# Two steps later for the pages' mask, maximum, exponentials and weights in the attention of a hybrid decoder step

## The chip, the cores and the metric

One Trainium2 chip; the kernel runs on its 8 cores at the same time. The metric is device time in microseconds (us) of the slowest core.

## What is computed

One inference step of one decoder layer, for a prompt of 512 tokens and for 8 samples of 4 tokens with a paged past of 2048. Each core takes 64 prompt tokens and one sample. The layer normalises, projects, runs three head groups, gates them and projects out:

```python
P = prepare(x, c, ...)                      # adaLN, RMS norm, one input projection
o_a = nsa_core(...)                         # A: compressed, selected and window attention, gated
o_c = dsa_core(...)                         # C: attention over the top keys of an indexer
o_b = pool_mix(...)                         # B: trailing means
y = finish(x, P['gate'], o_a, o_b, o_c, P['silu'], w_out)
```

What the change touches is the sample's selected branch of A, together with the sample's C heads. The compressed branch's weights are summed by blocks of 64 keys, 16 blocks are kept, and the softmax runs over the kept ones:

```python
p_slc = slc_importance(p_c.sum(axis=3), ns)
top_v, top_i = lax.top_k(score, min(SLC_TOP, ns))
s_s = jnp.einsum('bktgd,bktnsd->bktgns', qt, k_s) * scale + bias_s
p_s = masked_softmax(s_s, ok_s)
o_s = jnp.einsum('bktgm,bktmd->btkgd', p_s, v_s)
```

The kernel doesn't gather the kept blocks: it computes all 2052 scores and adds a large negative number to those of the blocks that are not kept.

## The kernel before

Each engine has its own program, written out by hand in the order in which the engine is to run it; semaphores tie them together. SyncE (SP) streams the weights as tiles of 1 MB through a ring of slots, in one fixed order; a slot is refilled when TensorE has released it (`w_used`). GpSimd's queue (POOL) gathers pages and stores outputs.

After the input projection comes the attention. The sample's page scores are in `sS` (another name for `wrk`): 48 rows (32 of A's heads and tokens, 16 of C's) by 2052 keys. The prompt's attention is six units of two heads each: units 0 to 3 of group A (three branches each: compressed, selected, window), units 4 and 5 of group C. Units use two score buffers `SP0` and `SP1` in turn. All engines run one software pipeline over `n` from 0 to 8, each with its own hand-written step:

- TensorE (lines 1026 to 1038): `qk(n)`, the scores of unit n; before it, for n = 0, 2, 4, `gate_sum(8 + n / 2)`, line 933, which sums the partial products of the adaLN gate out of `mpart`; `turn_p(n - 2)`, transposes of the weights (lines 972 to 975); in step 2 `block_sums`; `gate_part(n + 2)`, two tiles of the adaLN gate's weights (line 603); `pv(n - 3)`, the values (lines 985 to 992). In step 6 there is `gate_sum(11)` behind `turn_p(4)`.
- VectorE (lines 1745 to 1756): `scores(n)` adds the bias, finds the maxima and signals `q_s`; `norm(n - 1)` divides and signals `q_p`; `take_window(n - 2)` copies transposes (`q_td`); `gated(n - 3)` takes the product out of its bank (`q_m`, line 1689). Behind these, in some steps, a step of the sample from `sample_steps`: `compressed_weights` in step 1, `choose_blocks` in step 2, `page_weights` in step 4.
- ScalarE (lines 1354 to 1365): for n = 0, 2, 4, 6 `take_partial(8 + n / 2)` copies the adaLN gate's bank to `mpart` (line 1151), which `gate_sum` waits for; `exps(n)` waits for `q_s` of the unit (line 1340); `take_p(n - 2)` copies transposes (line 1347). In step 4 `take_partial(10)` comes ahead of `exps(4)`. At the head of step 3 stand the exponentials of the pages, line 1357, which wait for the second count of `un_s`.

Each engine takes its instructions in this order, so what waits holds up what is behind it. `scores(u)` for u of 2 or more waits for `turn_p(u - 2)`, as it writes the same `SP` buffer. `pv(u)` waits for `gated(u - 1)`, which frees the bank.

`choose_blocks` builds the blocks' mask `bmask`, scales the compressed and window weights (`un_p`), adds the mask to `sS` (line 1718), finds the maximum of `sS` by row (line 1719), negates it and signals `un_s` (line 1720). ScalarE's line 1357 takes the exponentials in place, with their sum, and signals `un_e`. `page_weights` (lines 1722 to 1727) divides by the sum. Behind the loop TensorE transposes `sW`, `sC` and, after a second count of `un_p`, `sS` (lines 1044 to 1053), takes the values and starts the output projection, lines 1089 to 1130, 16 tiles of weights, two of them in side buffers. SP's queue waits for `q_s` at 6 (line 468) ahead of the second side tile.

Of the kernel before, what the change touches and what calls it, by code (L numbers as in the profile page):

```python
# [177 lines left out]
def build(nc, I, O):  # L178
    order = stream_order()
    with ExitStack() as ctx:  # L180
# [209 lines left out]
        def bc(ap, n):  # L390
            return ap.unsqueeze(2).broadcast_to([ap.shape[0], ap.shape[1], n])
# [742 lines left out]
        def _(act):  # L1134
# [12 lines left out]
            def take_partial(i, b):  # L1147
                act.wait_ge(w_used, used("ada", ADA_CHUNKS[i], 3))
                if i:
                    act.wait_ge(ad_ps, i)  # L1150
                act.copy(mpart[:, 0:512], b[:, :]).then_inc(ad_ev, 1)  # L1151
# [156 lines left out]
            for j, blk in enumerate(KV_BLOCKS):  # L1308
# [11 lines left out]
                if blk in NORMED:  # L1320
                    n = NORMED.index(blk)
# [13 lines left out]
            def exps(u):  # L1335
                s, a = SP_[u % 2], 16 * (u % 4)
                act.wait_ge(q_s, u + 1)
                parts = ((1024, NCP, 0), (0, T, 1), (512, T, 2)) if unit(u)[0] == "A" else ((0, T, 1),)
                for off, n, r in parts:
                    last = A(s[:, off:off + n], s[:, off:off + n], ACT.Exp, bias=as_[:, a + 3 + r:a + 4 + r], accum_out=as_[:, a + 6 + r:a + 7 + r])  # L1340
                last.then_inc(q_e, 1)

            def take_p(u):
                act.wait_ge(q_t, u + 1)
                if u >= 2:
                    act.wait_ge(q_o, u - 1)
                act.copy(PTP[u % 2][:, 0:T], bank[3][:, :]).then_inc(q_ta, 1)

            def first_exps():
                act.wait_ge(un_s, 1)  # L1350
                A(sC[:, 0:NCS], sC[:, 0:NCS], ACT.Exp, bias=us[0:32, 4:5], accum_out=us[0:32, 8:9])
                A(sW[:, :], sW[:, :], ACT.Exp, bias=us[0:32, 5:6], accum_out=us[0:32, 9:10]).then_inc(un_e, 1)

            for n in range(NU + 3):
                if n == 3:
                    act.wait_ge(un_s, 2)
                    A(sS[:, 0:LS], sS[:, 0:LS], ACT.Exp, bias=us[:, 6:7], accum_out=us[:, 10:11]).then_inc(un_e, 1)
                if n in (0, 2, 4, 6):
                    take_partial(8 + n // 2, bank[7])
                if n == 0:  # L1360
                    first_exps()
                if n < NU:
                    exps(n)
                if 0 <= n - 2 < NU:
                    take_p(n - 2)
# [25 lines left out]
        def _(v):  # L1391
# [3 lines left out]
            def link(ins):  # L1395

                ins.then_inc(dve, 1)
                linked[0] += 1
                v.wait_ge(dve, linked[0])
# [297 lines left out]
            def choose_blocks():  # L1697

                v.wait_ge(im_ps, 1)
                v.wait_ge(sp_ok, 1)  # L1700
                link(V.memset(imp[:, :], 0.0))
                V.tensor_copy(imp[:, 1:1 + NCS], bank[6][0:32, 0:NCS]).then_inc(im_rd, 1)
                v.wait_ge(im_rd, 1)
                at = [imp[:, k:k + 4 * (NSB - 1) + 1:4] for k in range(5)]
                t = imp[:, 136:136 + NSB]
                link(V.tensor_tensor(t, at[1], at[2], ALU.add))
                link(V.tensor_tensor(t, t, at[3], ALU.add))
                link(V.scalar_tensor_tensor(out=t, in0=t, scalar=2.0, in1=at[0], op0=ALU.mult, op1=ALU.add))
                link(V.tensor_tensor(t, t, at[4], ALU.add))
                link(V.tensor_tensor(t, t, con[0:32, K_FB:K_FB + NSB], ALU.max))  # L1710
                for _ in range(TOPB // 8):
                    link(V.max(us[0:32, 24:32], t))
                    link(V.match_replace(t, us[0:32, 24:32], t, MARK))
                link(V.tensor_scalar(bmask[:, 0:NSB], t, MARK, NEG, ALU.not_equal, ALU.mult))
                V.tensor_scalar(sC[:, 0:NCS], sC[:, 0:NCS], gateS[:, 0:1], None, ALU.mult)
                V.tensor_scalar(sW[:, :], sW[:, :], us[0:32, 13:14], gateS[:, 2:3], ALU.mult, ALU.mult).then_inc(un_p, 1)
                s3 = sS[0:32, 0:PAST].rearrange("p (n s) -> p n s", s=64)
                link(V.tensor_tensor(s3, s3, bc(bmask[:, 0:32], 64), ALU.add))
                link(V.tensor_reduce(us[:, 2:3], sS[:, 0:LS], AX.X, ALU.max))
                V.tensor_scalar(us[:, 6:7], us[:, 2:3], -1.0, None, ALU.mult).then_inc(un_s, 1)  # L1720

# [20 lines left out]
            link(V.tensor_reduce(us[0:32, 1:2], sW[:, :], AX.X, ALU.max))  # L1742
            V.tensor_scalar(us[0:32, 4:6], us[0:32, 0:2], -1.0, None, ALU.mult).then_inc(un_s, 1)

            sample_steps = {1: compressed_weights, 2: choose_blocks, 4: page_weights}
            for n in range(NU + 3):
                if n < NU:
                    scores(n)
# [152 lines left out]
```

## Time and profile before

| | us |
|---|---|
| median of 3 runs | 709.53 (707.09 to 748.97) |
| the profiled execution, whole | 716.29 |
| its span, core 7 (slowest) | 714.3 |
| spans of the eight cores | 689.5 to 714.3 |

### The profile page before, as it was taken

What the parts mean: (1) busy time and instruction counts of PE and PEld (TensorE: products, weight loads), DVE (VectorE), ACT (ScalarE), POOL (GpSimd) and SP (SyncE); (2) the same over time, 40 slices, a digit from 0 to 9 for tenths busy, and PEclk for the clock granted to TensorE, in tenths of its full rate; (3) what the DMA queues carried; (4) which work ended last, traced back from release to release, by engine and by line L of the source; (5) the groups of instructions that cost most, each with busy time, mean ns of one, the idle gap of its engine ahead of it and who ended that gap; (6) DMA issues with size and microseconds to landing.
All of it is one profiled execution on the core that took longest, in us unless ns stands there. A gap on an engine that the chain in (4) does not pass through costs nothing.

```text
span 714.3 us, 8131 instructions; the slowest of 8 cores (689.5 to 714.3 us)
## 1 busy us (share of the span) xinstructions
PE 628.8 (88%) x3462; PEld 378.6 (53%) x3462; DVE 325.4 (46%) x500; ACT 95.5 (13%) x214; POOL 80.7 (11%) x110
## 2 busy tenths in 40 slices
PE   3095597898899999998989999999899998699996
PEld 0074465453369865482828884664746644367221
DVE  1241071011020239999495896798541214851122
ACT  1031110000003111010101121110001112321000
POOL 5400071000050300000012140102000000000000
PEclk9999697787788889999999999999999998889998
DMA  8899989979999735559497557385473669954672
GB/s 245 230 295 340 315 240 318 340 251 331 334 326 151 130 101 121 136 161 265 150 286 221 174 181 250 122 245 156 164 252 113 228 223 311 323 182 172 236 276 108
DMA packets 25899, 160.79 MB, mean 225 GB/s; under 512 B 4557, under 2 KB 4733, under 8 KB 9047
## 3 DMA queue, kind: packets, MB, share of 16 engines
q1 hardware_dynamic: 19296, 135.94, 58.5%
q0 software_dynamic: 5680, 23.10, 13.2%
q10 hardware_dynamic: 888, 1.25, 0.7%
q8 instruction: 27, 0.44, 0.3%
q14 instruction: 8, 0.07, 0.1%
HBM read 158.93 MB, written 4.17 MB: 228 GB/s over the span
## 4 chain that ended last, share of the span: by engine, by line
PE 70%; DMA 20%; DVE 5%; POOL 2%; issue 2%; ACT 1%; SPq 0%; DVEq 0%
PE bank L922 25%; DMA ring<-in_stream 18%; PE bank L650 8%; PE bank L603 4%; PE bank L882 3%; PE bank L1092 3%; PE bank L875 2%; POOL raw L493 2%; PE bank L1098 2%; PE bank L902 2%; PE bank L663 2%; PE bank L888 2%; DVE wkp L1524 1%; PE bank L710 1%; DVE st L1523 1%
## 5 line engine op out<-in xcount | busy, mean ns | idle before, releaser
L922 PE MATMUL bank<-hT,ring 128*128 128x258 f32 x832 | 198.1, 392 | 4.7 <-DMA ring<-in_stream 4.7
L922 PEld LDWEIGHTS bank<-hT,ring 128*128 128x128 f32 x832 | 158.9, 195 | 42.6 <-DMA ring<-in_stream 9.9
L650 PE MATMUL bank<-xt,ring 128*128 128x256 f32 x256 | 66.9, 427 | 7.9 <-DMA ring<-in_stream 7.9
L1541 DVE MAX8 st<-wrk 16x8 f32<-16x2052 f32 x32 | 73.2, 2288 | 1.1
L1542 DVE MATCH_REPLACE8 wrk<-st,wrk 16x2052 f32<-16x2052 f32 x32 | 72.6, 2270 | 0.0
L603 PE MATMUL bank<-ring,cpad 128*32 128x512 f32 x384 | 57.2, 684 | 17.0 <-DMA ring<-in_stream 16.9
L650 PEld LDWEIGHTS bank<-xt,ring 128*128 128x128 f32 x256 | 54.9, 217 | 22.8 <-DMA ring<-in_stream 12.7
L882 PE MATMUL bank<-ring,hT 128*64 128x512 f32 x224 | 53.1, 603 | 4.5 <-DMA ring<-in_stream 4.5
L1422 DVE TENSOR_TENSOR modT<-bank,vec 128x8 f32<-128x8 f32 x8 | 1.0, 161 | 83.5 <-PE bank L615 83.5
L882 PEld LDWEIGHTS bank<-ring,hT 128*64 128x64 f32 x224 | 14.0, 136 | 39.6 <-issue 33.4
L603 PEld LDWEIGHTS bank<-ring,cpad 128*32 128x32 f32 x384 | 9.3, 113 | 42.0 <-DMA ring<-in_stream 26.2
L493 POOL DMA_INDIRECT rest<-in_pool_rest,idx x16 | 15.3, 956 | 115.5 <-ACT sq L1151 87.6
L888 PE MATMUL bank<-ring,hT 128*4 128x512 f32 x224 | 26.8, 592 | 0.7 <-DMA ring<-in_stream 0.7
L1494 DVE RECIPROCAL rs<-rs 128x516 f32<-128x516 f32 x5 | 16.9, 3378 | 22.9 <-issue 12.6
L1092 PE MATMUL bank<-ring,siluT 128*64 128x512 f32 x112 | 26.2, 600 | 1.2 <-DMA ring<-in_stream 0.7
L1151 ACT COPY sq<-bank 128x512 f32<-128x512 f32 x12 | 7.0, 584 | 128.9 <-PE bank L603 128.9
L663 PE MATMUL bank<-hT,wf 128*128 128x258 f32 x64 | 22.9, 492 | 0.0
L1567 DVE TENSOR_SCALAR et<-et 128x272 f32<-128x272 f32 x4 | 1.2, 302 | 42.9 <-ACT et L1283 42.9
L493 POOL DMA_INDIRECT kidx<-in_pool_kidx,idx x16 | 15.4, 965 | 39.1 <-PE bank L650 35.1
L645 PE MATMUL bank<-zero,con 128*128 128x257 f32 x8 | 3.2, 533 | 17.9 <-DVE xt L1427 16.6
L663 PEld LDWEIGHTS bank<-hT,wf 128*128 128x128 f32 x64 | 13.5, 235 | 10.0 <-issue 8.4
L1450 DVE TENSOR_TENSOR b1e<-bank,vec 128x1 f32<-128x1 f32 x4 | 0.6, 153 | 37.3 <-PE bank L650 37.3
(362 smaller groups left out, 672.0 us busy)
## 6 DMA issues: line engine op xcount, KB each, us to landing
ring<-in_stream SPq DMA_DIRECT2D x123, 1024.0 KB, 9.6
hT<-in_xT SPq DMA_DIRECT2D x4, 1032.0 KB, 12.8
wf<-in_w_first POOLq DMA_DIRECT2D x1, 3808.0 KB, 21.4
aside<-in_stream SPq DMA_DIRECT2D x2, 1024.0 KB, 11.0
bias_repeated<-bias_rows POOLq DMA_DIRECT2D x1, 1728.0 KB, 25.4
bias<-bias_repeated POOLq DMA_DIRECT2D x12, 128.0 KB, 10.6
out_win_old<-in_win_rows POOLq DMA_DIRECT2D x1, 1016.0 KB, 10.0
xres<-in_x_own POOLq DMA_DIRECT2D x1, 544.0 KB, 5.7
```

Source lines behind the costliest of these rows:

```text
L493: pool.indirect_dma_start(out=out, out_offset=None, in_=table, in_offset=bass.IndirectOffsetOnAxis(ap=idx[:, i:i + 1], axis=0)).then_inc(s ...
L603: last = mm(b[r:r + 32, 0:512], cpad[:, 32 * k:32 * k + 32], w[:, x * 512:(x + 1) * 512], start=(q == 0), stop=(q == 3), tile_position=(0, r))
L650: last = mm(bank[4 + hb][:, p:p + 256], w[:, x * 256 + hb * P:x * 256 + (hb + 1) * P], xt4[:, kv, s, 2 * p:2 * p + 256], start=False, stop ...
L663: last = mm(bank[2 + f][:, 0:HALF], wf[:, F_CK + k * P:F_CK + (k + 1) * P], hT3[:, k, halves[f]], start=(k == 0), stop=(k == KD - 1))
L875: last = mm(bank[6][32 * q:32 * q + NCP, 0:256], cmp3[:, q, tap:tap + 16 * (NCP - 1) + 1:16], w[:, (q // 2) * 1024 + x * 256:(q // 2) * 10 ...
L882: last = mm(bank[2][r:r + NQ, 0:512], hT3[:, k, OWN0:T], w[:, x * 512:(x + 1) * 512], start=(k < 2), stop=(k >= KD - 2), tile_position=(0, r))
L888: last = mm(bank[3][r:r + DT, 0:512], hT3[:, k, T:TT], w[:, x * 512:(x + 1) * 512], start=(q == 0), stop=(q == 3), tile_position=(0, r))
L922: last = mm(bank[b0 + f][:, 0:HALF], w[:, k * P:(k + 1) * P], hT3[:, k, halves[f]], start=(k == 0), stop=(k == KD - 1))
L1092: last = mm(bank[2 + n % 2][r:r + NQ, 0:512], mix3[:, k, 0:NQ], w[:, x * 512:(x + 1) * 512], start=(k < 2), stop=(k >= KD - 2), tile_posit ...
L1494: link(V.reciprocal(rs[:, :], rs[:, :]))
L1541: link(V.max(st[32:48, 56:64], wrk[32:48, 0:LS]))
L1542: link(V.match_replace(wrk[32:48, 0:LS], st[32:48, 56:64], wrk[32:48, 0:LS], MARK))
```

## The change

`choose_blocks` ends with the weights of the compressed and window branches. The mask's addition to `sS` becomes `mask_blocks`, in VectorE's step 3; the maximum and its negative become `page_maximum`, in step 4. ScalarE's exponentials of the pages move from the head of step 3 to the head of step 5, and `page_weights` from VectorE's step 4 to its step 6. The sample's steps stand behind `scores`, `norm`, `take_window` and `gated` of the same step, as before. TensorE's, SyncE's and GpSimd's programs are as they were.

```diff
@@ ScalarE
             for n in range(NU + 3):
-                if n == 3:
+                if n == 5:
                     act.wait_ge(un_s, 2)
                     A(sS[:, 0:LS], sS[:, 0:LS], ACT.Exp, bias=us[:, 6:7], accum_out=us[:, 10:11]).then_inc(un_e, 1)
                 if n in (0, 2, 4, 6):
@@ VectorE
                 link(V.tensor_scalar(bmask[:, 0:NSB], t, MARK, NEG, ALU.not_equal, ALU.mult))
                 V.tensor_scalar(sC[:, 0:NCS], sC[:, 0:NCS], gateS[:, 0:1], None, ALU.mult)
                 V.tensor_scalar(sW[:, :], sW[:, :], us[0:32, 13:14], gateS[:, 2:3], ALU.mult, ALU.mult).then_inc(un_p, 1)
+
+            def mask_blocks():
                 s3 = sS[0:32, 0:PAST].rearrange("p (n s) -> p n s", s=64)
                 link(V.tensor_tensor(s3, s3, bc(bmask[:, 0:32], 64), ALU.add))
+
+            def page_maximum():
                 link(V.tensor_reduce(us[:, 2:3], sS[:, 0:LS], AX.X, ALU.max))
                 V.tensor_scalar(us[:, 6:7], us[:, 2:3], -1.0, None, ALU.mult).then_inc(un_s, 1)
 
@@
-            sample_steps = {1: compressed_weights, 2: choose_blocks, 4: page_weights}
+            sample_steps = {1: compressed_weights, 2: choose_blocks, 3: mask_blocks, 4: page_maximum, 6: page_weights}
             for n in range(NU + 3):
```

`link` makes VectorE wait for the end of the instruction in it.

## Rows read from the trace of the kernel before

**Rows 1.** Part 1 of the page: busy us, share of the span, instructions.

```profile
PE 628.8 (88%) x3462; PEld 378.6 (53%) x3462; DVE 325.4 (46%) x500; ACT 95.5 (13%) x214; POOL 80.7 (11%) x110
```

**Rows 2.** Waits, 560 to 714 us: who for whom, us in total, times, longest.

```profile
PE bank L933 <- ACT sq L1151: 9.8, 2, 7.8
...
PE bank L1092 <- DMA ring<-in_stream: 0.7, 1, 0.7
...
ACT wrk L1357 <- DVE us L1720: 8.4, 1, 8.4
```

**Rows 3.** Chain of work that ended last, in time: start, us, what.

```profile
618.41 2.29 DVE us L1719
...
620.91 1.64 ACT wrk L1357
```

**Rows 4.** Timeline, DVE: start, us, line, operation, count [idle before <-releaser].

```profile
616.10 2.27 DVE L1718 TENSOR_TENSOR wrk<-wrk,bmask 32x2048 f32<-32x2048 f32 x1
...
620.84 0.19 DVE L1402 CUSTOM_DVE_ANT_0 SP<-bank,biasC 128x31 f32<-128x31 f32 x1
...
622.30 0.17 DVE L1657 TENSOR_SCALAR as__143<-as__143 128x3 f32<-128x3 f32 x1
...
631.60 0.69 DVE L1659 TENSOR_TENSOR SP<-bank,bias 128x512 f32<-128x512 f32 x1 [6.61 <-PE bank L975]
...
635.88 0.29 DVE L1689 TENSOR_TENSOR siluT<-bank,siluT 128x128 f32<-128x128 f32 x1 [0.33 <-PE bank L989]
...
636.09 0.13 DVE L1724 TENSOR_SCALAR us<-us 48x1 f32<-48x1 f32 x1
...
637.88 0.67 DVE L1659 TENSOR_TENSOR SP<-bank,bias 128x512 f32<-128x512 f32 x1
...
645.59 0.29 DVE L1689 TENSOR_TENSOR siluT<-bank,siluT 128x128 f32<-128x128 f32 x1 [2.55 <-PE bank L989]
...
647.19 0.29 DVE L1689 TENSOR_TENSOR siluT<-bank,siluT 128x128 f32<-128x128 f32 x1 [1.31 <-PE bank L992]
```

**Rows 5.** Timeline, ACT, the same columns.

```profile
622.91 0.31 ACT L1340 ACTIVATE SP<-SP,as__143 128x31 f32<-128x31 f32 x1
...
625.10 0.58 ACT L1151 COPY sq<-bank 128x512 f32<-128x512 f32 x1
...
639.51 0.72 ACT L1340 ACTIVATE SP<-SP,as__143 128x512 f32<-128x512 f32 x1 [4.97 <-DVE as__143 L1661]
...
640.70 0.59 ACT L1151 COPY sq<-bank 128x512 f32<-128x512 f32 x1
```

**Rows 6.** Timeline, PE, the same columns, core 7.

```profile
617.00 1.06 PE L989 MATMUL bank<-PTP,vnat 128*128 128x128 f32 x8
...
625.82 1.84 PE L933 MATMUL bank<-con,sq 128*128 128x2 f32 x8 [7.76 <-ACT sq L1151]
...
631.42 2.02 PE L603 MATMUL bank<-ring,cpad 128*32 128x512 f32 x16
...
642.20 0.95 PE L933 MATMUL bank<-con,sq 128*128 128x2 f32 x8
...
647.63 1.13 PE L992 MATMUL bank<-PTP,vnat 128*128 128x128 f32 x8 [0.47 <-DVE siluT L1689]
```

**Rows 7.** PE by stretch (granted clock: PEclk); timelines, cores 7, 1, 6, 0.

```profile
626.00:632.00 6.00, 6.00 (x27) 4.13 (x31) 0.40 (x1) 0.00 (x0) 0.00 (x0) 0.53 0.04 15
...
601.05 1.84 PE L933 MATMUL bank<-con,sq 128*128 128x2 f32 x8 [2.05 <-ACT sq L1151]
...
582.61 1.02 PE L933 MATMUL bank<-con,sq 128*128 128x2 f32 x8 [1.82 <-ACT sq L1151]
...
594.69 1.02 PE L933 MATMUL bank<-con,sq 128*128 128x2 f32 x8 [2.28 <-ACT sq L1151]
...
617.56 1.84 PE L933 MATMUL bank<-con,sq 128*128 128x2 f32 x8 [7.74 <-ACT sq L1151]
```

**Rows 8.** Timeline, PE, first matmul of the output projection.

```profile
659.69 1.94 PE L1092 MATMUL bank<-ring,siluT 128*64 128x512 f32 x8 [0.43 <-DVE siluT L1771]
```

## The prediction

> **What bounds the kernel now.** Read the busy shares first, then the waits of the last 150 us, then the chain of waits, then the engines' timelines. TensorE is busy for 88% of the span [rows 1], so the end moves only where TensorE stands still or runs at the low clock. In the last 150 us there is one such place of size: line 933 (`gate_sum`) waited for ScalarE's copy on line 1151 twice, 9.8 us in all, and 7.8 of that in one piece [rows 2]. TensorE's waits for the weight stream in the output projection come to 0.7 us there [rows 2].
>
> The chain of waits shows what the 7.8 us are made of [rows 3]: on VectorE the mask of the pages and then their maximum (line 1719, 2.29 us), then on ScalarE the exponentials of the pages (line 1357), then, on ScalarE's timeline, those of unit 3 (line 1340, from 622.91) and two copies, the second of which (line 1151, 625.10) TensorE waits for [rows 5]. The timelines say why this is an order of queues and not of data. The last matmuls of `pv(0)` end at 617.00 + 1.06 = 618.06, and `gate_sum(10)` starts at 625.82 [rows 6]. `gate_sum(10)` needs only the copy of a bank that TensorE itself had filled long before; that copy opens ScalarE's step 4 and stands behind the pages' exponentials, `exps(3)` and `take_p(1)` of step 3. ScalarE waited 8.4 us in front of the first of these, for VectorE's line 1720 [rows 2].
>
> **The change, part by part.** I count in the profiled execution (span 714.3, whole time 716.29 us) and mark each shift against it. No instruction is added or dropped: the mask, the maximum and its negative, the exponentials and the weights are the same five operations on the same tiles, and no DMA moves. SP's queue has one wait on this stretch, for `q_s` at 6, ahead of the second side tile; its producer is covered under the third part.
>
> *What leaves step 2 of VectorE and step 3 of ScalarE.* `scores(3)` starts at 620.84; the mask started at 616.10 and needs nothing that `scores(3)` doesn't have. So `scores(3)` can start 4.74 us earlier: 2.31 for the mask and 2.43 for the maximum with its negation [rows 3, 4]. Its last instruction then goes from 622.30 to 617.56 and ends 0.17 later, at 617.73 [rows 4]. ScalarE now has nothing ahead of `exps(3)`, so that starts at about 617.75, where it started at 622.91 behind the pages' exponentials [rows 5]. From there to `gate_sum(10)` the order is unchanged, 625.82 - 622.91 = 2.91 us [rows 5, 6]: `gate_sum(10)` starts at 620.66 and not at 625.82, **5.16 us earlier**. That is more than the 4.74, since the exponentials go from ScalarE's queue as well, and less than the whole 6.7 us of the three operations (4.74 + 2.00), since `exps(3)` then waits for `scores(3)`.
>
> *The mask in step 3.* It stands behind `gated(0)` and in front of `scores(4)`. VectorE's free stretch before `scores(4)` was 6.61 us, from 624.99 to 631.60 [rows 4], since `scores(4)` waits for the transposes of unit 2. That stretch begins 4.74 us earlier in the changed kernel, at 620.25, and the mask ends at 622.56; the transposes end 5.16 earlier, at 626.44. So the mask costs **nothing**, hidden by TensorE's `gate_sum(10)`, `qk(4)` and `turn_p(2)` with 3.9 us to spare. If this cover were gone, it would cost its 2.31 us.
>
> *The maximum in step 4, the exponentials in step 5.* Here the weights of the pages (lines 1724 to 1727) go and the maximum comes, both between `gated(1)` and `scores(5)`: 637.88 - 636.09 = 1.79 us out [rows 4], 2.43 in, so `scores(5)` is 0.64 later. ScalarE's exponentials begin 2.50 us after the maximum (620.91 - 618.41, [rows 3, 5]), in the old times at 636.09 + 2.50 = 638.59, and hold ScalarE for 2.00 us (620.91 to 622.91 [rows 5]) until 640.59. `exps(5)` started at 639.51, so what is behind it comes 1.08 us later: `take_partial(11)` at 641.78 and not 640.70 [rows 5]. `gate_sum` starts 0.72 us after such a copy starts (625.82 - 625.10 [rows 5, 6]), so `gate_sum(11)` at 642.50, where it was 642.20 [rows 6]: **0.30 us later**. Behind the waiting exponentials stand `exps(5)`, `take_p(3)` and this copy; `take_p(3)` feeds `turn_p(4)`, which comes inside the same 0.3. SP's wait for `q_s` at 6 shifts by 0.64 later and 5.16 earlier, so the second side tile is asked for earlier than before.
>
> *The weights in step 6.* They come to stand between `gated(3)` and `gated(4)`. `gated(3)` started at 645.59 and now at 645.89; 0.21 us on (as 636.09 - 635.88, the start of `gated(1)` to that of the weights, [rows 4]) the weights start, and 1.79 later `gated(4)` can, at 647.89 instead of 647.19 [rows 4]. `pv(5)` waited for `gated(4)` already [rows 6], so it is **0.70 us later**, which includes the 0.30. The last transposes of the pages need the weights and come after `pv(5)`, so nothing else waits.
>
> *The sum.* 5.16 - 0.70 = 4.46, say **4.5 us** out of every core's attention. The output projection starts at 655.2 and not at 659.69 [rows 8] and then takes what it took; the projection follows TensorE's own release of the ring's slots. All eight cores show the same wait, 7.74 us on core 0 [rows 7] to 7.76 on core 7 [rows 6], so the slowest core moves like core 7. The profiled execution would go from 716.3 to 711.8; it is 6.8 us over the median of the runs shown, which goes from 709.53 to **705.1**.
>
> *The clock, which the sum leaves as it was.* From 626 to 632 us the granted clock is 0.53 [rows 7]: across TensorE's wait it fell to the lower of its two levels (1.2 of 2.4 GHz), and `gate_sum(10)` to `turn_p(2)` ran there, 631.42 - 625.82 = 5.60 us [rows 6]. At the upper level that work takes half, 2.80. The wait that remains is 620.66 - 618.06 = 2.6 us. The nearest rows are those of the earlier wait for the same copy: on core 1 it was 1.82 us and on core 6 2.28, and `gate_sum(9)` ran in 1.02 us, at the upper level; on core 7 it was 2.05 us, and the same eight matmuls took 1.84, at the lower [rows 7]. Of the eight cores five kept the clock there, between those two waits, and three lost it. With 2.6 us I take the loss as the somewhat likelier, so a change of nothing here; the other bound is a further 2.8 us.
>
> The Trainium skill ("TensorE: Matmul & The Clock Gate", "HAM oscillation") says that a kernel whose matmuls are parted by waits pays for the throttle's return in every round. By that rule the shortened wait is still a wait and the 5.6 us stay slow, as in the sum; without it the time would be 2.8 us less. The trace has both outcomes for the nearest wait, so it does not settle the rule here.
>
> **The rivals.** *The clock holds.* All of the above, and the 5.60 us shrink to 2.80: the gain is 4.46 + 2.80 = 7.3 us, 702.3. For it: five cores of eight kept the clock across 1.82 to 2.28 us. Against it: 2.6 is longer, and three lost it. The mask stays hidden even so (it ends at 622.56, the transposes at 626.44 - 2.80 = 623.64).
>
> *The gain doesn't reach the end.* The attention is shorter, but the output projection then stands and waits for the stream: all 4.5 us given back, 709.5. For it: core 7 has waits for the stream in that stage. Against it: they come to 0.7 us [rows 2], and the first projection tiles are asked for by TensorE's own progress, so their requests come earlier by the same amount.
>
> *The moved work loses its cover (the other side).* Place: VectorE's queue in front of `scores(4)` and `scores(5)`, and ScalarE's in front of `exps(5)`. If all of it were bare there, the path would carry 2.31 + 2.43 + 2.00 and the weights' 1.79 in their new place, 8.5 us, against 5.16 won: 3.4 us slower, 712.9. It decides from the point where more than 5.16 of the 8.5 are bare. For it: in steps 5 to 8 VectorE and TensorE run close together. Against it: the 6.61 us before `scores(4)`; without the mask only 6.2 us are left to be bare, and 1.08 of them already showed only 0.3.
>
> **How the numbers follow.** The forecast as summed 0.50, the clock holds 0.33, the gain doesn't reach the end 0.12, the cover is lost 0.05. The likeliest gives 705.1 us; its own range is 702 to 708, as the undisturbed times shown lie some us apart (707.09, 709.53). For 8 in 10 the range takes in the clock's case with the same 3 us below it (702.3 - 3 = 699) and the case of no gain with 2 us above (711.5); what it leaves out is most of the last rival and the tails. 2% of 709.5 is 14 us, about what a measurement of this kernel can tell from no change; no case gets there, so within 2% has 0.94, and 0.03 each is left for faster and slower.
>
> **What would show it.** TensorE's wait before `gate_sum(10)` of 2.6 us, from 7.8; VectorE's `scores(3)` straight behind line 1716's product; the mask followed by an idle stretch before `scores(4)`; `gate_sum(11)` and `pv(5)` with waits some 0.3 to 0.7 us longer; the granted clock just behind `gate_sum(10)` tells the first two cases apart; from `gate_sum(10)`'s predecessor `pv(0)` to the first projection matmul 41.6 us before (659.69 - 618.06) and 37.2 after, or 34.4. I am wrong if a new wait over 1 us stands in steps 4 to 8, or if the projection's waits for the stream grow past their 0.7 us.

## The result and the profile after

The changed kernel takes 0.9924 of the time before, with a 95% interval of 0.99 to 0.9949: on 710.72 us, the median of the 19 runs of the kernel before, that is 5.4 us less (3.6 to 7.1). The median of the 19 runs after is 705.11 us. In a second measurement (run g below) the ratio was 0.9943 (0.9913 to 0.9972). By the measure of 2% it is no difference; by the interval it is faster. Ratios are taken over undisturbed runs only, as in some executions one die runs at a lower clock; where that befell a profiled execution, only the other die's cores are read here.

The profiled execution after spans 702.2 us, and its slowest core is core 1. Its times from the start can't be set against those of before, as the cores reach the attention at different times (the sample's scores begin at 557 to 573 us, by core). So I read one stretch that holds all that the change touches: from the end of `pv(0)` to the first matmul of the output projection, 41.6 us on core 7 before (659.69 - 618.06, [rows 6, 8]). The waits, 550 to 702 us, core 1 (who for whom, us in total, times, longest; the 4.9 us are 2.3 ahead of `gate_sum(9)` and 2.6 ahead of `gate_sum(10)`), against [rows 2]:

```profile
PE bank L933 <- ACT sq L1151: 4.9, 2, 2.6
...
PE bank L992 <- DVE siluT L1689: 0.9, 1, 0.9
...
ACT wrk L1357 <- DVE us L1724: 4.1, 1, 4.1
...
DVE SP L1659 <- PE bank L975: 2.8, 1, 2.8
```

The long wait for the copy went from 7.8 to 2.6 us; the wait of `pv(5)` for `gated(4)` went from 0.5 to 0.9. TensorE's timeline, core 1, against [rows 6, 8] (start, us, line, operation, count, idle before and releaser):

```profile
611.62 1.06 PE L989 MATMUL bank<-PTP,vnat 128*128 128x128 f32 x8
615.27 1.02 PE L933 MATMUL bank<-con,sq 128*128 128x2 f32 x8 [2.59 <-ACT sq L1151]
...
619.63 2.09 PE L603 MATMUL bank<-ring,cpad 128*32 128x512 f32 x16
...
630.68 1.02 PE L933 MATMUL bank<-con,sq 128*128 128x2 f32 x8
...
636.56 1.13 PE L992 MATMUL bank<-PTP,vnat 128*128 128x128 f32 x8 [0.86 <-DVE siluT L1689]
...
648.62 1.94 PE L1092 MATMUL bank<-ring,siluT 128*64 128x512 f32 x8 [0.43 <-DVE siluT L1775]
```

VectorE's timeline, core 1, against [rows 4]:

```profile
610.26 0.53 DVE L1716 TENSOR_SCALAR sW<-sW,us,gateS 32x516 f32<-32x516 f32 x1
610.71 0.17 DVE L1402 CUSTOM_DVE_ANT_0 SP<-bank,biasC 128x31 f32<-128x31 f32 x1
...
612.15 0.17 DVE L1657 TENSOR_SCALAR as__143<-as__143 128x3 f32<-128x3 f32 x1
...
614.77 2.27 DVE L1720 TENSOR_TENSOR wrk<-wrk,bmask 32x2048 f32<-32x2048 f32 x1
619.83 0.69 DVE L1659 TENSOR_TENSOR SP<-bank,bias 128x512 f32<-128x512 f32 x1 [2.79 <-PE bank L975]
...
624.36 2.27 DVE L1723 TENSOR_REDUCE us<-wrk 48x1 f32<-48x2052 f32 x1
...
626.74 0.69 DVE L1659 TENSOR_TENSOR SP<-bank,bias 128x512 f32<-128x512 f32 x1
...
634.34 0.14 DVE L1728 TENSOR_SCALAR us<-us 48x1 f32<-48x1 f32 x1
...
636.14 0.28 DVE L1689 TENSOR_TENSOR siluT<-bank,siluT 128x128 f32<-128x128 f32 x1
```

`scores(3)` stands straight behind line 1716. The mask (now line 1720) is followed by 2.79 us in which VectorE waits for TensorE: it is hidden. The maximum (1723) has no idle time behind it: `scores(5)` follows at once. The weights (1728) stand right ahead of `gated(4)`, which TensorE waits for. ScalarE's timeline, core 1, against [rows 5]:

```profile
612.35 0.32 ACT L1340 ACTIVATE SP<-SP,as__143 128x31 f32<-128x31 f32 x1 [5.24 <-DVE as__143 L1657]
...
614.55 0.57 ACT L1151 COPY sq<-bank 128x512 f32<-128x512 f32 x1
...
626.84 2.01 ACT L1357 ACTIVATE wrk<-wrk,us 48x2052 f32<-48x2052 f32 x1 [4.08 <-DVE us L1724]
...
628.85 0.71 ACT L1340 ACTIVATE SP<-SP,as__143 128x512 f32<-128x512 f32 x1
...
630.02 0.58 ACT L1151 COPY sq<-bank 128x512 f32<-128x512 f32 x1
```

**The clock.** The eight cores split. On six `gate_sum(10)` took 1.66 to 1.84 us, at or near the lower level; on cores 0 and 1 it took 1.18 and 1.02, and the clock fell just behind it. TensorE of core 7, then the granted clock (the third number from the right) of stretches of core 7 and of core 1 (615 to 617 us holds `gate_sum(10)`, 617 to 619 what follows):

```profile
597.38 1.84 PE L933 MATMUL bank<-con,sq 128*128 128x2 f32 x8 [2.60 <-ACT sq L1151]
...
602.98 2.42 PE L603 MATMUL bank<-ring,cpad 128*32 128x512 f32 x16
```

```profile
595.00:597.00 2.00, 0.00 (x0) 0.00 (x0) 2.00 (x7) 2.00 (x6) 0.00 (x0) 1.00 0.97 410
597.00:599.00 2.00, 1.62 (x8) 1.65 (x8) 2.00 (x1) 0.23 (x1) 0.00 (x0) 0.55 1.01 426
```

```profile
615.00:617.00 2.00, 1.73 (x10) 1.42 (x11) 2.00 (x1) 0.12 (x1) 0.00 (x0) 0.90 1.04 426
617.00:619.00 2.00, 2.00 (x8) 1.39 (x7) 0.04 (x1) 0.00 (x0) 0.00 (x0) 0.50 1.01 356
```

The table has the stretch in its parts, in us, read from TensorE's timeline of all eight cores, for both kernels and for the runs e1 to f3, which are told below (`gp(6)` is `gate_part(6)`; in brackets single cores that stand apart, in the last column the 95% interval; of e4 cores 4 to 7, of g cores 0 to 3).

| kernel | wait for the copy | `gate_sum(10)` to `gp(6)` | `gp(6)` to `gate_sum(11)` | from there to the projection | whole: `pv(0)` to the projection | time, ratio to before |
|---|---|---|---|---|---|---|
| before | 7.75 | 5.4 to 5.6 | 10.7 to 10.9 | 17.5 (19.2) | 41.3 to 41.8 (43.2) | 1 |
| changed | 2.60 | 5.4 to 5.6; two cores 4.4, 4.6 | 11.4 to 11.7; 10.9, 11.1 | 17.9 (19.6) | 37.5 to 37.6 (39.3); 35.9, 36.0 | 0.9924 (0.99 to 0.9949) |
| g, the same | 2.6 | 4.0 to 4.6 | 10.9 to 11.4 | 17.9 | 35.9 to 36.0 | 0.9943 (0.9913 to 0.9972) |
| e1 | 7.0 to 7.4 | 5.5 to 5.6 | 10.7 to 11.2 | 17.9 (19.6) | 41.2 to 42.0 (43.5) | 1.0061 (0.9979 to 1.0142) |
| e2 | 11.7 to 11.8 | 5.2 to 5.6 | 10.7 to 11.0 | 17.5 (19.2) | 45.2 to 45.8 (47.3) | 1.0049 (0.9993 to 1.0104) |
| e3 | 2.60 | five 4.3 to 4.6; three 5.6 | 10.7 to 11.0; 11.2 to 11.3 | 17.5 | 35.3; 36.9 to 37.0 | 0.9945 (0.9894 to 0.9995) |
| e4 | 0 | 3.4 | 11.6 | two 17.9; two 21.1, 21.2 | 32.7; 35.9, 36.0 | 0.9919 (0.9858 to 0.9979) |
| e5 | 0 | six 2.8; two 3.4 | 11.4 to 12.0 | five 17.9; three 18.9 to 21.1 | 31.9 to 32.5; 33.2 to 36.4 | 0.986 (0.9692 to 1.0027) |
| e6 | 2.5, filled | 2.93 | 10.9 | four 17.9; four 19.6 to 21.1 | 34.3; 35.9 to 37.5 | 0.9896 (0.9779 to 1.0013) |
| e7 | 2.60 | 5.2 to 5.5 (4.5) | 11.6 to 11.9 (10.9) | 17.9 | 37.6 (36.0) | 0.9951 (0.9902 to 1.0001) |
| e8 | 2.6 | 4.0 to 5.6 | 13.2 to 14.2 | 19.5 to 20.8 | 41.1 to 41.6 (39.8) | none |
| f1 | 2.60 | four 4.6; four 5.3 to 5.6 | 10.9; 11.4 to 11.8 | 17.55 | 35.6; 37.2 | 0.9946 (0.9901 to 0.9991) |
| f2 | 0 | six 2.8 to 2.9; two 3.4 | 11.4 to 12.1 | six 17.5; 18.8, 19.2 | 31.5 to 32.8; 33.4, 33.6 | 0.9809 (0.9759 to 0.9859) |
| f3 | 0 | 2.83 | 11.4 to 12.0 | 17.6 | 31.7 to 32.3 | 0.9849 (0.98 to 0.9898) |

The mean of the eight cores' whole goes from 41.75 us to 37.37, 4.4 less. The projection itself is as long as it was, 47.1 us to the last sum on seven of eight cores, before and after; on the eighth it has one wait for the stream, of 0.72 us before and 0.59 after.

### The profile page after: what moved, and what is told of

Same layout as the page of the kernel before. It is cut to its first block, busy times and chain, and to the rows that moved or that the text cites. A ratio compares the mean times of both kernels' runs of the same rounds, so it can differ in the third digit from the quotient of the medians.

```text
span 702.2 us, 8131 instructions; the slowest of 8 cores (685.9 to 702.2 us)
## 1 busy us (share of the span) xinstructions
PE 627.9 (89%) x3462; PEld 375.2 (53%) x3462; DVE 325.3 (46%) x500; ACT 95.1 (14%) x214; POOL 81.0 (12%) x110
## 4 chain that ended last, share of the span: by engine, by line
PE 72%; DMA 17%; DVE 5%; issue 2%; POOL 2%; ACT 1%; SPq 0%; DVEq 0%
PE bank L922 25%; DMA ring<-in_stream 15%; PE bank L650 9%; PE bank L882 5%; PE bank L603 5%; PE bank L1092 4%; PE bank L888 3%; PE bank L1098 2%; PE bank L875 2%; POOL raw L493 2%; PE bank L902 2%; DVE wkp L1524 1%; DVE st L1523 1%; PE bank L663 1%; PE bank L710 1%
## 5 line engine op out<-in xcount | busy, mean ns | idle before, releaser
L922 PE MATMUL bank<-hT,ring 128*128 128x258 f32 x832 | 193.8, 386 | 3.5 <-DMA ring<-in_stream 3.5
L922 PEld LDWEIGHTS bank<-hT,ring 128*128 128x128 f32 x832 | 156.0, 191 | 39.6 <-DMA ring<-in_stream 9.4
L603 PE MATMUL bank<-ring,cpad 128*32 128x512 f32 x384 | 61.7, 705 | 16.9 <-DMA ring<-in_stream 12.1
L650 PE MATMUL bank<-xt,ring 128*128 128x256 f32 x256 | 71.4, 449 | 5.9 <-DMA ring<-in_stream 5.9
L650 PEld LDWEIGHTS bank<-xt,ring 128*128 128x128 f32 x256 | 58.1, 229 | 23.0 <-DMA ring<-in_stream 9.9
L882 PEld LDWEIGHTS bank<-ring,hT 128*64 128x64 f32 x224 | 14.0, 136 | 36.9 <-issue 33.4
L1494 DVE RECIPROCAL rs<-rs 128x516 f32<-128x516 f32 x5 | 16.9, 3378 | 21.1 <-issue 12.6
L645 PE MATMUL bank<-zero,con 128*128 128x257 f32 x8 | 3.4, 563 | 17.9 <-DVE xt L1427 17.0
## 6 DMA issues: line engine op xcount, KB each, us to landing
wf<-in_w_first POOLq DMA_DIRECT2D x1, 3808.0 KB, 21.2
aside<-in_stream SPq DMA_DIRECT2D x2, 1024.0 KB, 11.7
bias<-bias_repeated POOLq DMA_DIRECT2D x12, 128.0 KB, 11.4
```

The source lines that it names most:

```text
L603: last = mm(b[r:r + 32, 0:512], cpad[:, 32 * k:32 * k + 32], w[:, x * 512:(x + 1) * 512], start=(q == 0), stop=(q == 3), tile_position=(0, r))
L650: last = mm(bank[4 + hb][:, p:p + 256], w[:, x * 256 + hb * P:x * 256 + (hb + 1) * P], xt4[:, kv, s, 2 * p:2 * p + 256], start=False, stop ...
L882: last = mm(bank[2][r:r + NQ, 0:512], hT3[:, k, OWN0:T], w[:, x * 512:(x + 1) * 512], start=(k < 2), stop=(k >= KD - 2), tile_position=(0, r))
L922: last = mm(bank[b0 + f][:, 0:HALF], w[:, k * P:(k + 1) * P], hT3[:, k, halves[f]], start=(k == 0), stop=(k == KD - 1))
L1494: link(V.reciprocal(rs[:, :], rs[:, :]))
```

## The experiments

The theory: TensorE waits ahead of `gate_sum(10)` for its turn in two queues, VectorE's (mask and maximum ahead of `scores(3)`) and ScalarE's (the pages' exponentials ahead of `exps(3)`), and both parts of the change are needed. The rivals: one queue alone; a wait for data; the clock; a gain that the day made.

**e1, ScalarE's part alone.** Diff against the changed kernel:

```diff
-            sample_steps = {1: compressed_weights, 2: choose_blocks, 3: mask_blocks, 4: page_maximum, 6: page_weights}
+            def choose_and_maximum():
+                choose_blocks()
+                mask_blocks()
+                page_maximum()
+            sample_steps = {1: compressed_weights, 2: choose_and_maximum, 6: page_weights}
```

> Mask and maximum stay in VectorE's step 2 as in the kernel before; only ScalarE's exponentials of the pages go to step 5 and the weights to step 6. My theory (two queues, VectorE's scores(3) is the later): exps(3) starts when scores(3) ends, at 622.50 in the times of before instead of 622.91, so TensorE's wait ahead of gate_sum(10) shrinks only from 7.75 to about 7.35 us, and from the end of pv(0) to the first matmul of the output projection it is about 41.6 us (before 41.75, changed 37.5). Time about that of before, 710.5. Rival (the exponentials in ScalarE's queue are what holds the copy): 2.0 us off that wait, time 708.7.

Measured, TensorE of core 1:

```profile
617.88 1.84 PE L933 MATMUL bank<-con,sq 128*128 128x2 f32 x8 [7.36 <-ACT sq L1151]
```

The wait shrinks by 0.4 us, as expected, and the whole stays at 41.2 to 42.0. Taking the exponentials away from ScalarE's queue takes 0.4 us off the wait by itself, and the time shows no gain.

**e2, VectorE's part alone.** Mask and maximum in step 3, exponentials at the head of ScalarE's step 3, as before:

```diff
-                if n == 5:
+                if n == 3:
                     act.wait_ge(un_s, 2)
...
-            sample_steps = {... 3: mask_blocks, 4: page_maximum, 6: page_weights}
+            def mask_and_maximum():
+                mask_blocks()
+                page_maximum()
+            sample_steps = {... 3: mask_and_maximum, 4: page_weights}
```

> Mask and maximum both go to VectorE's step 3, behind gated(0); ScalarE's exponentials stay at the head of step 3 and the weights in step 4. My theory: scores(3) is 4.74 us earlier, but ScalarE waits for a maximum that now ends at about 625.0 and begins exps(3) at 627.06 instead of 622.91. TensorE's wait ahead of gate_sum(10) grows from 7.75 to 11.9 us, pv(0) to the projection from 41.75 to about 45.9, time some 4.2 us over before, 714.9. Rival (VectorE's queue alone holds the chain): 4.7 us faster than before, 706.

Measured, TensorE of core 4:

```profile
614.51 1.83 PE L933 MATMUL bank<-con,sq 128*128 128x2 f32 x8 [11.80 <-ACT sq L1151]
```

The wait grows by 4.05 us and the whole by about 3.8; the time tends the same way, though its interval reaches just below 1. So neither part gives the gain alone, and this one makes the wait longer.

**e3, one step later instead of two.** Mask and maximum in step 3, exponentials in ScalarE's step 4 behind the copy, weights in step 4:

```diff
-                if n == 5:
-                    act.wait_ge(un_s, 2)
-                    A(sS[:, 0:LS], ...)
                 if n in (0, 2, 4, 6):
                     take_partial(8 + n // 2, bank[7])
                 if n == 0:
                     first_exps()
+                if n == 4:
+                    act.wait_ge(un_s, 2)
+                    A(sS[:, 0:LS], ...)
...
-            sample_steps = {... 3: mask_blocks, 4: page_maximum, 6: page_weights}
+            sample_steps = {... 3: mask_and_maximum, 4: page_weights}
```

Here `mask_and_maximum` is that of e2.

> Mask and maximum both in VectorE's step 3, ScalarE's exponentials in step 4 behind the copy that TensorE waits for, the weights in step 4 as before. My theory: the wait ahead of gate_sum(10) is 2.6 us as in the changed kernel; mask and maximum (4.74 us) end at 625.0 and are hidden by gate_sum(10) to turn_p(2) while these run at the low clock (end at 626.4), and stand bare by up to 1.4 us where the clock holds; steps 5 and 6 lose the changed kernel's extra 0.7 to 1.1 us. From pv(0) to the projection about 36.5 us against 37.5 in the changed kernel, time about 704. Rival (the moved work has no cover): mask and maximum bare before scores(4), 4.7 us more, 42.

The wait is 2.60 and the last two parts are those of before, 10.7 and 17.5: 35.3 us where the clock fell late and 37.0 where it fell at once, each 0.6 less than in the changed kernel. The 4.7 us of mask and maximum were hidden: VectorE still waits for TensorE behind them, 1.51 us on core 1 and 0.49 on core 0, where the clock fell late. The interval of the time doesn't part it from the changed kernel.

**e4, the copy first.** `take_partial(10)` goes ahead of `exps(3)`:

```diff
-                if n in (0, 2, 4, 6):
-                    take_partial(8 + n // 2, bank[7])
+                if n in (0, 2, 3, 6):
+                    take_partial(8 + (n + 1) // 2, bank[7])
```

> The changed kernel, and ScalarE's copy take_partial(10) goes ahead of exps(3) instead of behind take_p(1). My theory: the 2.6 us that are left of TensorE's wait are ScalarE's queue (exps(3) and take_p(1), 2.2 us), since the data of the copy has been there since the end of gate_part(5). The wait goes to below 0.3 us, the clock stays at its upper level, and gate_sum(10) to the next gate_part takes 2.8 to 3.3 us and not 5.6; then the mask stands bare by about 1.5 us. From pv(0) to the projection about 32.8 us (changed kernel 37.5), time about 700.6. Rival (the wait is for scores(3), by qk(4)'s own wait): the wait stays near 2.6 and the time at 705.

Measured, TensorE of core 4:

```profile
606.42 0.95 PE L933 MATMUL bank<-con,sq 128*128 128x2 f32 x8
607.23 1.11 PE L962 MATMUL bank<-ckT,cqP 128*128 128x512 f32 x2
608.70 0.63 PE L972 MATMUL bank<-con,SP 128*128 128x128 f32 x4 [0.36 <-DVE PTP L1683]
```

No wait is left, and the matmuls run at the upper level: the remaining 2.6 us were ScalarE's queue too. `gate_sum(10)` to `gp(6)` takes 3.4 us, with a new wait of 0.36 us in it: the transposes now come early enough to wait for VectorE (line 1683). The mask has lost its cover. VectorE of core 4:

```profile
608.68 2.27 DVE L1720 TENSOR_TENSOR wrk<-wrk,bmask 32x2048 f32<-32x2048 f32 x1
610.99 0.69 DVE L1659 TENSOR_TENSOR SP<-bank,bias 128x512 f32<-128x512 f32 x1
```

`scores(4)` follows the mask at once, 1.1 us behind the transposes (they end at 609.27 + 0.60 = 609.87), and `gp(6)` to `gate_sum(11)` takes 11.6 us, where it takes 10.9 with the mask hidden and the clock up (e6). On two of the four cores the whole is 32.7 us, for the 32.8 expected; on the other two 3.2 us come back behind `gate_sum(11)`, where I had expected nothing. The ratio rests on two times, 702.92 and 704.48 us.

The copy is not all that TensorE waits for ahead of `gate_sum(10)`: in the program `qk(4)` first waits for `q_s` at 4, which is `scores(3)` (line 949). In e4 `scores(3)` is done in time. In the kernel before it ended at 622.30 + 0.17 = 622.47, 4.4 us behind `pv(0)` [rows 4, 6], so that by this order the copy moved forward alone would have left some 4.4 of the 7.76 us. That is an estimate; no run here has the copy first without the change.

**e5, three copies first.**

```diff
-                if n in (0, 2, 4, 6):
-                    take_partial(8 + n // 2, bank[7])
+                if n in (0, 1, 3, 5):
+                    take_partial(8 + (n + 1) // 2, bank[7])
```

> The changed kernel, and three of ScalarE's copies of the adaLN gate's bank go ahead of the exponentials of their step: take_partial(9) ahead of exps(1), take_partial(10) ahead of exps(3), take_partial(11) ahead of exps(5). My theory: as with the one copy (about 32.8 us from pv(0) to the projection), and TensorE's wait ahead of gate_sum(9) also shrinks from 2.3 to about 0.7 us, with the clock held; from gate_sum(8) to the projection about 58 us, against 64.2 in the changed kernel and 68 to 70 before. Time about 699. Rival (delaying exps(1) and exps(5) costs as much as the copies win): no better than the one copy.

The wait ahead of `gate_sum(9)` is 0.80 us on all cores (1.8 to 2.3 before). From `gate_sum(8)` to the projection it takes 56.6 to 57.6 us on six cores (60.2 and 61.6 on the others), where the changed kernel takes 64.2 (65.9 on one). The median of its four runs is 696.28 us; the ratio's interval is wide and reaches 1.0027, so that the time alone doesn't show the gain. A new wait shows in `gate_part(5)`, for the stream (core 1):

```profile
603.45 1.07 PE L603 MATMUL bank<-ring,cpad 128*32 128x512 f32 x8 [1.20 <-DMA ring<-in_stream]
```

**e6, the clock by itself.** Three more matmuls in the place of the wait:

```diff
+                if u == 4:
+                    for _ in range(3):
+                        mm(bank[0][:, 0:T], cqP[:, h * NQ:(h + 2) * NQ], ckT[:, 0:T], start=True, stop=True)
                 if u in (0, 2, 4):
                     gate_sum(8 + u // 2)
```

> The changed kernel, and TensorE does three more matmuls of qk(4)'s kind, whose product is written over, in the place where it waits 2.6 us ahead of gate_sum(10). They measure the clock by itself: nothing that TensorE waits for comes earlier. My theory: the clock stays at its upper level, gate_sum(10) to the next gate_part takes 2.8 us and not 5.6, pv(0) to the projection 34.8 us instead of 37.5, time about 702.5. Rival (the 5.6 us are not the clock's, or it falls all the same): 37.5 or a little more, time 705 or 706.

Measured, TensorE of core 0:

```profile
608.00 1.05 PE L933 MATMUL bank<-con,sq 128*128 128x2 f32 x8
...
610.93 1.92 PE L603 MATMUL bank<-ring,cpad 128*32 128x512 f32 x16
```

`gate_sum(10)` to `gp(6)` takes 2.93 us on all eight cores (granted clock 1.00 from 605 to 613 us on core 0), and nothing that TensorE waits for came earlier. So the low clock costs 2.7 us there (5.6 - 2.9), and 0.5 more up to `gate_sum(11)` (11.4 - 10.9), as it reaches into `gp(6)`: the 3.2 us between 37.5 and 34.3. The mask stays hidden (core 0; the three lines added to TensorE's program make 1659 line 1662):

```profile
611.14 0.69 DVE L1662 TENSOR_TENSOR SP<-bank,bias 128x512 f32<-128x512 f32 x1 [1.28 <-PE bank L978]
```

Four cores end at 34.3; on the other four the clock falls behind `gate_sum(11)` instead, at a price of 1.7 to 3.2 us, as in e4. On core 4 the values' matmuls show it (the two of 1.08 and 1.06 us take 0.64 and 0.60 on core 1 of the run f2):

```profile
617.53 1.08 PE L1063 MATMUL bank<-vwinS,pT 128*32 128x256 f32 x8
618.38 1.06 PE L1064 MATMUL bank<-vcS,pT 127*32 127x256 f32 x2
```

```profile
624.65 0.64 PE L1060 MATMUL bank<-vwinS,pT 128*32 128x256 f32 x8
625.10 0.60 PE L1061 MATMUL bank<-vcS,pT 127*32 127x256 f32 x2
```

**e7, the mask twice.** The addition of the mask in `mask_blocks` stands in `for _ in range(2):`.

> The changed kernel with the mask added twice in VectorE's step 3, 2.3 us more of the same work. My theory (hidden, with 3.9 us to spare at the low clock and 1.1 where the clock holds): pv(0) to the projection stays at 37.5 us on cores that lose the clock, and is up to 1.2 longer where it holds; time 705 to 706. Rival (the moved work has no cover): 2.3 us longer on every core, time 707.4.

VectorE of core 4, then:

```profile
603.87 4.58 DVE L1721 TENSOR_TENSOR wrk<-wrk,bmask 32x2048 f32<-32x2048 f32 x2
610.06 0.69 DVE L1659 TENSOR_TENSOR SP<-bank,bias 128x512 f32<-128x512 f32 x1 [1.60 <-PE bank L975]
```

Even twice the mask leaves 1.6 us of waiting behind it, and the whole is 37.6 us (36.0 on one core), as in the changed kernel. In the changed kernel the mask costs nothing in step 3.

**e8, the maximum twice.** The maximum in `page_maximum` stands in `for _ in range(2):`.

> The changed kernel with the maximum taken twice in VectorE's step 4, 2.3 us more of the same work. My theory (this step stands on the path, as the exponentials of the pages and behind them exps(5), take_p(3) and the copy for gate_sum(11) wait for it): pv(0) to the projection 2.3 us longer, 39.8, TensorE's wait ahead of turn_p(4) or gate_sum(11) longer by that; time about 707.4. Rival (hidden like the mask): no change, 37.5 and 705.

ScalarE and TensorE of core 4:

```profile
624.92 2.01 ACT L1357 ACTIVATE wrk<-wrk,us 48x2052 f32<-48x2052 f32 x1 [7.25 <-DVE us L1725]
```

```profile
628.30 0.63 PE L975 MATMUL bank<-con,SP 128*128 128x128 f32 x4 [2.33 <-ACT PTP L1347]
...
630.13 1.94 PE L987 MATMUL bank<-PTP,vnat 128*128 128x128 f32 x8
```

The step is on the path: 2.33 us of new wait ahead of `turn_p(4)`. The whole grew by more than the 2.3 expected, to 41.1 to 41.6 on seven cores, since the new wait was followed by the low clock on all eight (the matmuls of 1.94 us above take 1.16 at the upper level; the granted clock of core 4 is 1.00 from 628.3 to 630 us and 0.55 from 630 to 633), which put 1.6 us and more on the part behind `gate_sum(11)`. Its four times lie from 707.66 to 769.97 us, and there is no ratio for them.

**g, f1, f2, f3**, in one comparison. g is the changed kernel; f1 is the changed kernel with

```diff
-            sample_steps = {... 4: page_maximum, 6: page_weights}
+            sample_steps = {... 4: page_maximum, 5: page_weights}
```

f2 is e5 with the same line; f3 is f2 and ahead of the wait in `pv(5)`

```diff
+                if u == 5:
+                    mm(bank[0][:, 0:T], cqP[:, h * NQ:(h + 2) * NQ], ckT[:, 0:T], start=True, stop=True)
```

> The changed kernel once more, on the same chip as the three runs beside it. From pv(0) to the projection 37.5 us on cores that lose the clock ahead of gate_sum(10) and 35.9 on those that lose it a little later, time about 705 and 0.99 of before. My theory and its rival (the gain was the chip's or the day's) differ only here: by the rival it is not faster than before.

> The changed kernel with the weights of the pages in VectorE's step 5, behind gated(2), and not in step 6. My theory: the exponentials end before gated(2), and norm(5) that is then behind the weights has 0.5 us or more to spare, so the 0.46 us that step 6 cost go: gate_sum(11) to the projection 17.5 us instead of 17.9, time 0.5 us less, about 704.6. Rival (the 0.46 us are not the weights' place): 17.9 as it was, or longer if norm(5) delays turn_p(5).

> The three copies ahead of the exponentials, and the weights in step 5: both gains together. My theory: from gate_sum(8) to the projection 56.2 us (56.7 with the copies alone), and the late fall of the clock behind gate_sum(11), which cost up to 3.2 us on single cores, is rarer with the shorter wait ahead of pv(5); time about 695.5. Rival (the late fall comes whenever the earlier one is avoided): gate_sum(11) to the projection still 19 to 21 us on some cores and the time at 697 or above.

> As the run with copies and step 5, and TensorE does one more matmul of 512 columns, whose product is written over, ahead of its wait in pv(5). It tests what the late fall of the clock hangs on. If it is the waits ahead of pv(4) and pv(5): no core shows the low clock behind gate_sum(11), and every core takes 17.5 to 17.9 us from there to the projection; time 695. If it is the small transposes that follow: some cores still fall, 19 to 21 us.

g repeats the gain. f1 takes 17.55 us from `gate_sum(11)` to the projection on all eight cores, 0.4 less than the changed kernel, so the weights' place in step 6 did cost that; the time can't tell it. f2 has the lowest ratio of all, 0.9809 (0.9759 to 0.9859) of before; its interval lies below that of the changed kernel, but not apart from those of e5 and f3. The late fall shows on two cores of eight. In f3 no core shows it:

```profile
623.58 1.02 PE L983 MATMUL bank<-ckT,cqP 128*128 128x512 f32 x2
624.44 1.05 PE L994 MATMUL bank<-PTP,vnat 128*128 128x128 f32 x8
```

On core 5 the filling matmul runs through the wait, and `pv(5)` follows without one. All eight cores take 17.6 us there. Its time, 0.9849 (0.98 to 0.9898), can't be told from f2's. That fits a late fall that hangs on the waits of the last steps, but does not show it: in f2 only two of eight cores had it without the filling matmul, so that none of eight in one profile can be chance, and in f1 and e7, where the clock had been lost earlier, no core had it either.

## Why the prediction was right, and where it was off

- *The wait for the copy, 7.76 to 2.60 us.* Measured 2.58 to 2.60 on all cores. The step that `scores(3)` then sets `exps(3)`, and with it the 5.16 us, holds; e1 and e2 show that both queues had to be cleared. One premise was incomplete: `gate_sum(10)` does not need only the copy, as TensorE waits ahead of it for `scores(3)` too (see e4). It did not touch the sum, since `scores(3)` came 4.74 us earlier as well.
- *The mask costs nothing in step 3.* It holds, and also twice (e7), and with the clock up (e6, 1.28 us to spare, for the 1.08 that the prediction's figures give). It ends where the copy goes first (e4).
- *Steps 5 and 6, 0.30 and 0.70 in all.* With the clock up, `gp(6)` to `gate_sum(11)` takes 10.89 in e6 against 10.69 where these steps are as before (e3), so 0.20; from there to the projection 17.94 against 17.48, so 0.46. Together 0.66 for 0.70; f1 shows that 0.4 of it was the weights' place, and e8 that the maximum stands bare.
- *The clock, "a change of nothing here".* This step was the weakest. I put two cases, lost as before or held. Six of the eight cores did the first, with one difference: where the clock was lost at once, the low level reached further into `gate_part(6)` (2.42 us on core 7 for 2.02 before [rows 6]), and the whole is 37.5 us where the sum gave 37.2. The other two (and the four that are read of g) did neither: there it was lost only behind `gate_sum(10)`, and the whole is 36.0, 1.5 us less than on the others: a little over half of the 2.8 us of the second case. On no core of these two profiles did it hold. The 2.8 us put on the clock up to `gp(6)` were the right size (2.7 by e6); the 0.5 us in `gp(6)` were not in the sum.

The nearest rows were also read too early. "Five kept the clock" at the earlier wait goes by `gate_sum(9)` alone. On four of the five (cores 1, 2, 3 and 5) the clock fell just behind it, in the products of `qk(2)`, and only core 6 kept it. Core 1 and core 6 of the kernel before:

```profile
583.71 1.91 PE L959 MATMUL bank<-kslcT,aqP 128*128 128x512 f32 x2
```

```profile
595.79 1.10 PE L959 MATMUL bank<-kslcT,aqP 128*128 128x512 f32 x2
```

So the third outcome stood in the trace already, and the 0.33 for the clock that holds rested on five cores where one had held it.

- *All of it reaches the end.* The projection takes its 47.1 us as before, with no longer wait for the stream; the rival of a gain given back to the stream falls. No new wait over 1 us stands in steps 4 to 8 (the longest is the 0.86 us of `pv(5)`). On the mean of the cores the stretch is 4.4 us shorter, for a forecast of 4.46, and the time by 3.6 to 7.1 us. That the mean meets the forecast so closely is luck: the clock took some 0.3 us more than the sum on most cores and gave 1.2 back on two. So is a median of 705.11 for the 705.1 forecast, as the median before was then 710.72 and not 709.53.
- *The rival of lost cover* falls with e7 for the mask; for the maximum its place was right (e8), but it took the weights' place, so that only the difference counts: 2.38 us on core 1 (624.36 to 626.74), where 1.79 stood.

In the Trainium skill ("TensorE: Matmul & The Clock Gate", "HAM oscillation") the rule that the prediction cites is told of a loop whose waits for data are longer than the matmuls between them; the prediction stretched it to one wait of 2.6 us. Most rows here go the same way: with the wait filled, 5.6 us became 2.93 (e6), and in e8 a new wait of 2.33 us brought a new stretch at the low level. One goes against it: core 6 of the kernel before kept the clock through a wait of 2.28 us.

## What to carry to other kernels

Where one engine waits long for a small copy, look at what stands ahead of that copy in its engine's queue, and ahead of what that waits for in the next: clearing one of two queues took 0.4 us off the wait, or made it 4 us longer. Work that is moved away should go behind the things that others wait for and where its own engine stands idle anyway; running the moved operation twice in its new place tells in one run whether it is hidden there. And once the blockers are gone, ask whether the copy itself can go first: with three copies first and the weights a step earlier (f2) the ratio went to 0.9809, beside 0.9943 for the changed kernel in the same comparison. Read the program, too, for what else the waiting engine waits for at that place.

## What I had not expected of the hardware

The clock fell in more places than one: behind a wait of 2.6 us at once on some cores and only after `gate_sum(10)` on others, and behind a wait of 2.33 us (e8, core 4) some 1.8 us after TensorE had gone on. Where it was kept up in one place (e4, e6), four of eight cores (e6) lost it some 7 to 10 us behind `gate_sum(11)`, in a stretch with waits of 0.9 us or less, and gave back 1.7 to 3.2 us; one such core is there before and one after the change too (19.2 and 19.6 in the table). With one more matmul of 1.02 us in the last wait no core showed such a fall (f3), which eight cores do not prove to be its doing.
